# Rebuilding the attention part of a hybrid decoder layer: bias load, key order, products and softmax

**Trace summary.** How to read it: one execution, slowest core, us unless ns; L and a number is a source line. 1 busy time by engine, 2 the same in 40 slices (tenths; PEclk the granted TensorE clock), 3 DMA queues, 4 the chain that set the end, 5 groups by cost and what they waited for, 6 DMA issues and landing times.

```text
span 334.8 us, 6035 instructions; the slowest of 8 cores (325.9 to 334.8 us)
## 1 busy us (share of the span) xinstructions
PE 307.9 (92%) x2409; PEld 299.4 (89%) x2409; DVE 252.3 (75%) x407; ACT 182.4 (54%) x325; POOL 142.5 (43%) x107
## 2 busy tenths in 40 slices
PE   5899808889999799789999999999999999999996
PEld 5679808778999699689999999999999999999996
DVE  2975707999965679938999999999999996555420
ACT  4558423665875376537666666666666654334310
POOL 5749302353635539907564747465655200000000
PEclk9799956997999799969999999999999999999999
DMA  7966629224233115525665555556555668767400
GB/s 186 239 240 191 137 74 313 106 92 161 65 126 127 63 65 187 183 72 163 210 190 192 178 195 158 196 165 193 179 192 178 174 162 251 201 207 210 144 31 16
DMA packets 18720, 53.66 MB, mean 160 GB/s; under 512 B 1883, under 2 KB 6276, under 8 KB 18692
## 3 DMA queue, kind: packets, MB, share of 16 engines
q1 hardware_dynamic: 18692, 53.28, 51.4%
HBM read 52.21 MB, written 2.11 MB: 162 GB/s over the span
## 4 chain that ended last, share of the span: by engine, by line
PE 68%; DVE 14%; DMA 11%; SPq 3%; POOL 2%; issue 1%; ACT 1%; DVEq 0%
PE psum L454 23%; PE psum L456 22%; PE psum L455 22%; DMA bias_band<-bias_rows 5%; DMA w_raw<-w_main 3%; DMA bias<-bias_band 3%; DVE square_sum L878 3%; DVE u_lo L1049 2%; POOL w_lo L365 2%; DVE scratch L941 1%; SPq L406 1%; SPq L402 1%; DVE h L983 1%; DVE h L1014 1%; DMA bias_rows<-h 1%
## 5 line engine op out<-in xcount | busy, mean ns | idle before, releaser
L365 POOL TENSOR_TENSOR w_lo<-w_raw,w_hi 128x512 fp32r<-128x512 f32 x88 | 131.7, 1522 | 114.0 <-ACT w_hi L674 114.0
L454 PE MATMUL psum<-u_hi,w_hi 128*128 128x258 f32 (+2 forms) x496 | 148.3, 299 | 6.7 <-DVE u_lo L884 3.5
L456 PE MATMUL psum<-u_hi,w_lo 128*128 128x258 f32 (+2 forms) x496 | 143.6, 289 | 0.0
L455 PE MATMUL psum<-u_lo,w_hi 128*128 128x258 f32 (+2 forms) x496 | 143.2, 289 | 0.0
L674 ACT ACTIVATE w_hi<-w_raw 128x1024 fp32r<-128x1024 f32 (+1 forms) x91 | 94.0, 1034 | 47.3 <-PE psum L456 28.7
L454 PEld LDWEIGHTS psum<-u_hi,w_hi 128*128 128x128 f32 x496 | 96.2, 194 | 11.8 <-DVE u_lo L1049 3.6
L455 PEld LDWEIGHTS psum<-u_lo,w_hi 128*128 128x128 f32 x496 | 96.6, 195 | 0.4
L456 PEld LDWEIGHTS psum<-u_hi,w_lo 128*128 128x128 f32 x496 | 96.1, 194 | 0.0
L365 DVE TENSOR_TENSOR w_lo<-w_raw,w_hi 128x1024 fp32r<-128x1024 f32 (+1 forms) x47 | 56.2, 1199 | 20.8 <-ACT w_hi L674 20.7
L454 PE MATMUL psum<-g_hi,w_hi 128*128 128x256 f32 (+1 forms) x240 | 68.4, 285 | 2.6 <-DVE g_lo L945 2.5
L455 PE MATMUL psum<-g_lo,w_hi 128*128 128x256 f32 (+1 forms) x240 | 67.8, 282 | 0.0
(11 more groups left out here) (131 smaller groups left out, 287.1 us busy)
## 6 DMA issues: line engine op xcount, KB each, us to landing
w_raw<-w_main SPq DMA_DIRECT2D x67, 512.0 KB, 3.6
w_raw<-w_down SPq DMA_DIRECT2D x16, 448.0 KB, 4.5
w_raw<-w_down SPq DMA_DIRECT2D x8, 512.0 KB, 4.5
w_raw<-w_main SPq DMA_DIRECT2D x6, 256.0 KB, 7.8
x_gains<-x SPq DMA_DIRECT2D x7, 193.0 KB, 6.1
bias_band<-bias_rows SPq DMA_DIRECT2D x1, 1024.0 KB
bias<-bias_band SPq DMA_DIRECT2D x1, 1024.0 KB, 8.6
out<-h SPq DMA_DIRECT2D x8, 128.0 KB, 4.4
```

Source lines behind the costliest of these rows:

```text
L365: rest = engine.tensor_tensor(w_lo[:, u % SLOTS, part], w_raw[:, u % RAW_SLOTS, part], w_hi[:, u % SLOTS, part].bitcast(F32), ALU.subtract)
L454: pe.matmul(o, hi, a_hi, start=first, stop=False)
L455: pe.matmul(o, hi, a_lo, start=False, stop=False)
L456: return pe.matmul(o, lo, a_hi, start=False, stop=last)
```

**Timings so far.**

- time, median of 3 (range): 336.6 us (334.5 to 336.93)
- profiled execution, span of the slowest core: 334.8 us
- spans of the 8 cores: 325.9 to 334.8 us
- TensorE busy: 307.9 us, 92%
- VectorE, ScalarE, GpSimd busy: 252.3, 182.4, 142.5 us
- stored band transfer, as the chain of waits has it: from 30.64 us, 16.50 us long
- band load, as the chain of waits has it: from 47.16 us, 8.61 us long
- longest wait of TensorE, at about 40.6 us, for the low part of a query tile (L957): 10.4 us
- first product of the up-projection: about 143.3 us

**Computes.**

```python
def sliding_window_attention(q, k, v, sinks, bias, d):
    ...
    logits = jnp.einsum('bnqhgd,bnkhd->bnhgqk', qb, kband).astype(jnp.float32) * scale + bias
    ...
    logits = jnp.where(valid[None, :, None, None], logits, NEG_INF)
    m = jnp.maximum(jnp.max(logits, axis=-1, keepdims=True), sink)
    p = jnp.exp(logits - m)
    denom = jnp.sum(p, axis=-1, keepdims=True) + jnp.exp(sink - m)
    probs = (p / denom).astype(v.dtype)
    out = jnp.einsum('bnhgqk,bnkhd->bnqhgd', probs, vband)

def reference(...):
        u = rms_norm(h, norm_mix_g[l])
        proj = jnp.einsum('bsd,de->bse', u, w_in[l])     # gate_b, gate_c, hc, q, k, v
        y_conv = gate_b * causal_dwconv(gate_c * hc, conv_w[l])
        q = rms_norm(q, q_norm_g[l]); k = rms_norm(k, k_norm_g[l])      # per head of 64
        y_attn = sliding_window_attention(q, k, v, sinks[l], bias, d)   # window 128, 8 heads, 2 KV heads
        y = jnp.concatenate([rms_norm(y_conv, ...), rms_norm(y_attn, ...)], axis=-1)
        h = h + jnp.einsum('bse,ed->bsd', y, w_out[l])
        u = rms_norm(h, norm_ffn_g[l])
        up = causal_dwconv(jnp.einsum('bsd,df->bsf', u, w_up[l]), ffn_conv_w[l]) + ffn_conv_b[l]
        g, val = up[..., :D_FF], up[..., D_FF:]
        h = h + jnp.einsum('bsf,fd->bsd', jax.nn.silu(g) * val, w_down[l])
```

**Modification.**

- The band in DRAM is gone. The 8 rows are stored as before, with the distance reversed, and two transfers of 512 KB read them straight into the bias tile, four heads each, with a step of one element from partition to partition. They are issued ahead of the loads of units 5 and 9. The rows are made ahead of the first projection.
- Keys and values are written in reversed order of tokens; the bias rows run the same way.
- Queries, keys, values and probabilities are no longer split: scores and weighted values are one plain fp32 product each in place of three fp32r ones. The high and low parts of the heads, the values and the probabilities go away; a copy out of PSUM remains, half on ScalarE, half on VectorE.
- The softmax becomes one instruction per head that adds scores and bias with the sign turned and takes the minimum, beginning with the sink; the sink enters the exponentials as one more column. The edge mask is a third block of the bias tile, made by ScalarE. Shares are all made on VectorE, per half.
- All low parts of the weights of units up to 29 are made by VectorE; GpSimd made those of 3 to 29 but for 6, 8 and 12. From unit 30 on nothing changes.
- The squares of x move from GpSimd to ScalarE, their sum becomes seven additions. The first convolution tap moves to ScalarE, and the multiplication by the root is left out; the statistic of the convolution branch gets a second product with a term for it.
- Many times in the list of steps are changed.

```diff
-EARLY_ON_VECTOR = (6, 8, 12)
-
 
 def rest_on_vector(u):
 
-    if u < U_UP + SLOTS - 1:
-        return u < HALVED or u in EARLY_ON_VECTOR
-    return u >= U_DOWN or u % 2 == 0
+    return u < U_UP + SLOTS - 1 or u >= U_DOWN or u % 2 == 0
...
-EVACUATED = {T_K: 5.3, Q_TILES[0]: 5.4, Q_TILES[1]: 6, T_V: 8.5, Q_TILES[2]: 10, Q_TILES[3]: 11.8}
-
-HEAD_STEPS = ((6.5, 8.1), (6.6, 9.1), (6.7, 11.1), (10.7, 12.1), (13.5, 13.6))
-AFTER_MEAN = (("head_root", 0.3), ("norm_head", 0.8), ("round_head", 1.2), ("split_head", 1.7))
-
-ATTENTION_STEPS = ((13.1, 17.15, 19.3, 21.1), (17.1, 20.15, 23.3, 25.6), (20.1, 24.15, 26.3, 28.1),
-                   (21.1, 26.15, 28.1, 30.1), (24.1, 28.15, 30.3, 32.1))
-AROUND_ATTENTION = ((("score", 0), ("softmax", 0.1), ("exponentials", 2.6)),
-                    (("sum_shares", 0), ("share", 0.85)),
-                    (("turn", 0), ("round_probs", -0.3), ("split_probs", -0.1)),
-                    (("weigh", 0), ("copy_attn", -0.3), ("sum_attn", 0.0)))
-OTHER_STEPS = ((4.2, "bias"), (4.3, "copy_bias"), (5.02, "mix_stat"), (5.03, "mix_root"),
-               (12.3, "turn_v"), (12.6, "round_v"), (13.1, "split_v"), (19.9, "halo_queries"),
-               (33.5, "attn_stat"), (33.6, "attn_root"), (33.8, "round_attn"), (34.9, "split_attn"))
+EVACUATED = {T_K: 3.6, Q_TILES[0]: 3.7, Q_TILES[1]: 6, T_V: 8.5, Q_TILES[2]: 10, Q_TILES[3]: 11.8}
+
+HEAD_STEPS = ((4.1, 5.5), (4.2, 6.5), (6.3, 7.5), (10.3, 11.3), (12.1, 13.1))
+AFTER_MEAN = (("head_root", 0.3), ("norm_head", 0.8))
+
+SINK_ORDER = (0, 1, 3, 2, 4)
+
+ATTENTION_STEPS = ((9.6, 13.1, 15.1), (13.05, 17.1, 19.1), (17.05, 21.1, 23.1),
+                   (21.05, 23.2, 25.1), (23.15, 27.1, 29.1))
+AROUND_ATTENTION = ((("score", 0), ("softmax", 0.1), ("exponentials", 0.2)),
+                    (("share", -0.6), ("turn", 0), ("copy_probs", 0.1)),
+                    (("weigh", 0), ("copy_attn", 0.3), ("sum_attn", 0.6)))
+OTHER_STEPS = ((-0.5, "bias"), (3.3, "mix_stat"), (3.4, "mix_root"),
+               (9.2, "mask_edge0"), (10.9, "turn_v"), (11.0, "copy_v"), (15.4, "mask_edge1"), (19.9, "halo_queries"),
+               (32.2, "attn_stat"), (32.3, "attn_root"), (32.6, "round_attn"), (33.6, "split_attn"))
 
 START = (0, 2, 1, 3)
+
+BIAS_AFTER = 1
...
-BIAS_AT = 9
+BIAS_AT = (5, 9)
...
-            for u in range(HALVED, BIAS_AT):
-                load(u)
             sp.wait_ge(rows_copied, 1)
             sp.dma_start(bias_rows, rows).then_inc(rows_stored, 16)
-            load(BIAS_AT)
-
-            sp.wait_ge(rows_stored, 16)
-            sp.dma_start(bias_band, bass.AP(tensor=bias_rows.tensor, offset=P - 1,
-                                            ap=[[REL, N_HEADS], [-1, P], [1, 2 * P]])).then_inc(band_stored, 16)
-            load(BIAS_AT + 1)
-            sp.wait_ge(band_stored, 16)
-            sp.dma_start(bias[:, :, :], bias_band.rearrange("n q j -> q n j")).then_inc(bias_loaded, 16)
+            sp.dma_start(fix[:, :, :], fixed.rearrange("p (n k) -> p n k", n=2)).then_inc(fixed_loaded, 16)
+
+            def load_bias(hf):
+
+                if hf == 0:
+                    sp.wait_ge(rows_stored, 16)
+                heads = slice(4 * hf, 4 * hf + 4)
+                sp.dma_start(bias[:, heads, 0:2, :].rearrange("p n b k -> p n (b k)"),
+                             bass.AP(tensor=bias_rows.tensor, offset=4 * hf * REL + 1,
+                                     ap=[[1, P], [REL, 4], [1, 2 * P]])).then_inc(bias_loaded[hf], 16)
+
             stores = {U_DOWN + DOWN_PARTS * (d + 1) + SLOTS + RAW_SLOTS - 2: d for d in range(KD)}
-            for u in range(BIAS_AT + 2, UNITS):
+            for u in range(HALVED, UNITS):
+                if u in BIAS_AT:
+                    load_bias(BIAS_AT.index(u))
...
-            for k in range(KD):
-                pool.wait_ge(x_loaded[k], 16)
-                pool.tensor_tensor(x_square[:, k, :], x_in[:, k, :], x_in[:, k, :], ALU.mult).then_inc(x_squared, 1)
...
+            def conv_statistic():
+
+                pe.wait_ge(y_square_added, CT)
+                pe.wait_ge(stat_read, ST_CONV)
+                o = psum[:, STAT_BANK, 0:T]
+                pe.matmul(o, mean_branch[:, :], y_square_sum[:, :], start=True, stop=False)
+                pe.matmul(o, mean_eps[:, :], square_sum[:, TX - T:], start=False, stop=True).then_inc(stat_done, 1)
 
             def project(s, half):
...
             def score(a):
                 if a == 0:
-                    pe.wait_ge(head_split, 3)
+                    pe.wait_ge(head_normed, 3)
+                    pe.wait_ge(v_scaled, 1)
                 else:
-                    pe.wait_ge(scores_read, a)
+                    pe.wait_ge(top_ready, tops_before(a))
                 if a == 2:
-                    pe.wait_ge(head_split, len(HEAD_TILES))
+                    pe.wait_ge(head_normed, len(HEAD_TILES))
                 if ATTENTION[a] is None:
-                    pe.wait_ge(halo_queries, 2)
-                    halo_hi, halo_lo = (q[:, :, :].rearrange("p n q -> p (n q)") for q in (halo_q_hi, halo_q_lo))
-                for e in range(2):
-                    part = slice(e * HEAD_DIM, (e + 1) * HEAD_DIM)
-                    if ATTENTION[a] is None:
-
-                        mm = passes(psum[:, S_BANK + e, 0:HALO_KEYS], halo_hi[part, :], halo_lo[part, :],
-                                    k_hi[part, 0:HALO_KEYS], k_lo[part, 0:HALO_KEYS], True, True)
-                        continue
-                    i, hf = ATTENTION[a]
-                    queries = slice(FFN_HALO + i * P, FFN_HALO + (i + 1) * P)
-                    keys = slice(FFN_HALO + i * P, FFN_HALO + (i + 2) * P)
-                    for n in range(2):
-                        mm = passes(psum[:, S_BANK + e, n * 2 * P:(n + 1) * 2 * P], q_hi[part, 2 * hf + n, queries],
-                                    q_lo[part, 2 * hf + n, queries], k_hi[part, keys], k_lo[part, keys], True, True)
+                    pe.wait_ge(halo_queries, 1)
+                for n in range(1 if ATTENTION[a] is None else 2):
+                    for e in range(2):
+                        part = slice(e * HEAD_DIM, (e + 1) * HEAD_DIM)
+                        if ATTENTION[a] is None:
+
+                            mm = pe.matmul(psum[:, S_BANK + e, 0:HALO_KEYS], halo_q[part, :, :].rearrange("p n q -> p (n q)"),
+                                           k32[part, OWN:OWN + HALO_KEYS], start=True, stop=True)
+                            continue
+                        i, hf = ATTENTION[a]
+                        queries = slice(FFN_HALO + i * P, FFN_HALO + (i + 1) * P)
+                        keys = slice((1 - i) * P, (3 - i) * P)
+                        mm = pe.matmul(psum[:, S_BANK + e, n * 2 * P:(n + 1) * 2 * P], q32[part, 2 * hf + n, queries],
+                                       k32[part, keys], start=True, stop=True)
                 mm.then_inc(scores_done, 1)
...
-                            vh, vl = (v[:, ATTENTION[a][0] + b, 2 * e:2 * e + 2, :].rearrange("p g d -> p (g d)")
-                                      for v in (v_hi, v_lo))
-                            ph, pl = (p[:, e, b * 2 * P:(b + 1) * 2 * P] for p in (probs_hi, probs_lo))
-                        mm = passes(o, vh, vl, ph, pl, (e, b) == (0, 0), (e, b) == (1, 1))
+                            values = v32[:, 1 - ATTENTION[a][0] + b, 2 * e:2 * e + 2, :].rearrange("p g d -> p (g d)")
+                            shares = probs_t[:, e, b * 2 * P:(b + 1) * 2 * P]
+                        mm = pe.matmul(o, values, shares, start=(e, b) == (0, 0), stop=(e, b) == (1, 1))
                 mm.then_inc(pv_done, 1)
...
+            def square_x(k):
+                act.activation(x_square[:, k, :], x_in[:, k, :], ACT.Square).then_inc(x_squared, 1)
...
-            def round_v():
+            def copy_v():
                 act.wait_ge(v_turned, 1)
-                act.activation(v_hi[:, :, 0:4:3, :],
-                               psum[:, PT_BANKS[0], 0:3 * P].rearrange("p (b e d) -> p b e d", b=3, e=2), ACT.Copy)
-                act.activation(vh_hi[0:HALO_PART, :, 0:4:3, :],
-                               psum[0:HALO_PART, PT_BANKS[1], 0:2 * P].rearrange("p (b e d) -> p b e d", b=2, e=2),
-                               ACT.Copy).then_inc(v_hi_done, 1)
+                act.wait_ge(zeros_set, 1)
+                act.activation(v32[:, :, 0:4:3, :],
+                               psum[:, PT_BANKS[0], 0:3 * P].rearrange("p (b e d) -> p b e d", b=3, e=2), ACT.Copy) \
+                   .then_inc(v_copied, 1)
+
+            def mask_edge(hf):
+
+                heads = slice(4 * hf, 4 * hf + 4)
+                act.wait_ge(bias_loaded[hf], 16)
+                act.activation(bias[:, heads, 2, :], bias[:, heads, 1, :], ACT.Identity, bias=vec[:, V_EDGE:V_EDGE + 1]) \
+                   .then_inc(edge_set, 1)
+
+            def set_sinks(a):
+                sink_at = logits_of(a).shape[2] - 1
```

(232 more changed lines are left out.)

184 lines of the change are left out of this document (73 added, 111 removed).

**After the run.** The kernel now needs 4.3% less time.

The changed kernel takes 321.31 us (median of 4, 320.85 to 322.34) against 335.99 us before (median of 4 in the same session). The ratio is 0.9569, with a 95% interval of 0.9545 to 0.9593.

A forecast was written before the change was run, and what follows sets the result against it. TensorE bounds the kernel from the up-projection on, so only the first 143 us can move. 336.6 - 9.5 - 3 - 2.5 - 2 + 2 + 1.5 = about 323, with fewer later clock dips 321 us; 8 in 10 between 312 and 331.

The forecast's parts named there:

- the hole: Around 40 us, ScalarE waits 10.6 us for a weight load behind the band transfer; removing it saves about 9.5 us of idle TensorE.
- the price of the two bias reads: First phase: the two strided bias loads delay units 5 and 9, costing 1 to 2 us, 1.5 in the sum.
- lighter attention: First phase: VectorE loses splits, maxima and masks, about as much as the 18 us of 16 more low parts.
- The forecast's own way to a slower kernel: Overlapping-row reads take 8 us or more each, VectorE falls behind, the hole returns in two places: about 341 us; slower: 0.04.
- 3 us of clock in the hole: After the hole, 10 us run at a granted clock of 0.66; closing it saves some 3 us more.
- later dips: After the hole the clock should dip less, which takes the forecast from about 323 to 321 us.
- 2 to 3 us in the output stage: Output stage: with GpSimd silent, each of 8 tiles takes 2.4 us against 2.9, a gain of 2 to 3 us.
- 2 us ahead of it: First phase: VectorE's 16 more low parts, 18 us, against about as much lost in splits, maxima and masks: perhaps 2 us gained.
- 2 us for 32 products: Attention: a plain fp32 product costs about 0.43 us in place of 0.36 for three passes; 32 of them add 2 us.

**Why the total was right and its main term was not.**

The forecast was 321 us and 321.31 was measured. The direction holds. That the size came out to within a microsecond is luck: the largest term, the hole, failed, the price of the two bias reads was too low, other terms were worth more or cost less than the sum had them, and the errors cancelled.

**Main cause of the outcome.** The 15 us come in three parts, the first two measured by adding them one after the other. Without the band in DRAM, with one direct strided read of the bias rows in its place, the old kernel went from 336.49 to 329.25 us (7.2 us). With all low parts of units 0 to 29 on VectorE as well it took 325.60 us (3.7 us more); in the changed kernel, giving the low parts of units 3 to 29 but for three back to GpSimd cost 6.6 us (321.31 to 327.91). The direct read had three executions, 328.92 to 330.51 us, so the border between the first two parts is uncertain by about a microsecond, and as those two kernels read the rows unreversed, their bias values are not the layer's, at the same sizes and the same work. The rest of the change, lighter attention, squares on ScalarE, the place of the reads and the new order, makes the last 4.3 us; of it only VectorE's load was tested by itself.

**The hole.** The forecast said that without the transfer of the band the hole at 40 to 51 us closes, 9.5 us of idle TensorE and 3 us of clock, against 1 to 2 us for the two bias reads. Both steps failed. In the old kernel the direct read alone gave 7.2 us: it took 10.3 us for its 1 MB, the weight load behind it took 12.17 us, and a wait of 5.6 us stayed. In the changed kernel the first read, 512 KB, is issued ahead of the load of unit 5 at about 17 us, while the first loads still keep DMA busy at a share of 0.93. A hole of 5.1 to 9.2 us, by core, opens there instead. Idle TensorE in the first 50 us fell by only 1.4 us (12.6 to 11.2, median of the cores).

The cause of the new hole is the read in flight ahead of the load, and hardly the queue's wait for the stored rows. The store took 7.10 us on the slowest core, but the raw slot for unit 5 came free only at 17.4 us and its load was issued at 17.7 (medians). That load then took 8.9 us. With the first read ahead of unit 7 in place of unit 5 it was issued at 17.1 us and took 4.8, and the kernel took 317.55 us, so 3.8 us of the change's own gain lie unused. The forecast's own way to a slower kernel, reads of 8 us or more each and VectorE falling behind so that the hole returns in two places, came true in half: the first read took 7.6 us and the second 6.7 (medians), and the hole returned once, with VectorE idle in it.

**The clock.** The forecast had 3 us of clock in the hole and took 2 us more for later dips. On the slowest core of the changed kernel the granted clock falls from 2.4 to 1.2 GHz (1.00 to 0.50) at about 29 us, after TensorE had done nothing from 25 us on, and stays there until past 38 us. So the first of the two failed: the mean granted clock from 0 to 50 us went down, from 0.92 to 0.86 (medians of the cores). The second held: from 50 to 145 us it went up from 0.94 to 1.00. What either is worth in time was not measured apart from the idle time around it.

**VectorE without GpSimd.** The forecast had 2 to 3 us in the output stage and 2 us ahead of it. The mechanism holds and the size was low for the output stage: the part behind the statistic of the convolution branch, which ends the projections and attention, got 5.1 us shorter in the old kernel with the direct read (218.4 to 213.3), and in the changed kernel it is 3.2 us shorter than with GpSimd back (218.1 to 214.9). An addition of two SBUF tiles of 258 columns took 1356 to 1510 ns beside GpSimd and 422 ns without, the scaling of the exponentials to shares 835 and 352 ns, while an operation with PSUM as one of its two large inputs took 480 and 482. By the Trainium skill, "SBUF — State Buffer", section "SBUF: two separate sides", VectorE and GpSimd arbitrate for one pair of ports as an exclusive lock, which a VectorE instruction needs when it has two SBUF inputs or runs in a 2-port mode. The trace agrees for the addition, with 1356 against 422 ns, and for the operation with PSUM, with 480 against 482. The scaling has one large SBUF input and would fall under the second condition; no row here shows in which mode it ran. Ahead of the output stage the forecast's 2 us were for the low parts against the lighter attention together; the low parts alone, with the old attention, gained nothing: the statistic started at 108.1 in place of 107.2 us.

**Plain fp32 products.** The forecast added 2 us for 32 products, from 0.43 us for a plain product against 0.36 for three fp32r passes. For the weighted values that is right: four products take 1.73 us, and the twelve passes before ran from 92.94 to 94.37 us in the trace of the kernel before, 1.43 us. But the scores, with 64 rows, take 1.06 us for four, and the twelve passes before took 1.26 (83.44 to 84.70). So a step of attention costs 0.1 us more, and four steps 0.4 us, not 2. The order of the row halves is not why: with both products of a half one behind the other four took 1.07 us and the kernel 321.45. Why 64 rows take less stays open. By the Trainium skill, "FP8 and Floating Point Precision", section "TensorE Precision Notes", true fp32 makes four passes; the 0.43 against 0.12 us of one fp32r pass, a ratio of 3.6, comes near it on 128 rows; the 64-row products, 0.27 us each, do not show it.

**Lighter attention.** The forecast gave it no more than the room it makes for low parts. Idle TensorE from 50 to 145 us fell from 6.6 to 2.6 us between the old attention with direct read and VectorE low parts and the changed kernel. VectorE's busy time fell by 13.3 us (251.8 to 238.5). Ten more additions on VectorE, which raised its busy time by 9.8 us (238.5 to 248.3), cost 2.7 us. At that price the 13.3 us are worth 3.6 of the 4.3 us, an estimate that takes work in other places of the list to cost the same. How the rest divides between the order of the steps, the shorter chain and the start was not separated.

**What to carry to other kernels.**

A wait that a transfer causes does not go away with the transfer if another one stands in the same queue ahead of the same loads: look at what the next load is in flight behind, and at how busy DMA is then. Before a wait of the queue is blamed, look at when the buffer of the held load comes free, and split the load's delay into a later issue and a longer flight: here they were 0.6 and 4.1 us. A small store in such a stretch can take as long as the large read that depends on it. Helping VectorE with GpSimd can cost more than it gives where VectorE works on SBUF tiles, as here by 6.6 us; compare the duration of one form with and without GpSimd beside it. When several terms of a sum come from one profile, test the largest alone, since a total that comes out right proves none of them.

**What the runs showed that was not expected.**

- A store of 12 KB to DRAM took 3.04 us at 27.6 us in the kernel before, and 7.10 us in the first 20 us of the changed one, with DMA share 0.93 from 10 to 20 us.
- A weight load of 512 KB took 8.9 us with a strided bias read of 512 KB issued just ahead of it, and 4.8 us with that read behind it (medians of eight cores, both issued at 17 to 18 us).
- Reading 1 MB from 12 KB of DRAM, 1 KB at a time with a step of 4 bytes, took 10.3 us to land; a contiguous band of the same size 8.6 us, and writing that band within DRAM 16.50 us.
- Four plain fp32 products of 256 columns on 64 rows took 1.06 us together and on 128 rows 1.73 us; the first alternate between the halves of the rows, and without that they took 1.07 us.
